# Two output products moved between the memory attention steps, and the second half of the output projection begun with half its rows for three tiles

## The chip, the cores and the metric

The kernel runs on the 8 cores of one Trainium2 chip. Each core works on its own 256 prompt tokens and one sample sequence of 8 tokens; the cores don't exchange data, each computes what it needs of the tokens ahead of its own. The metric is the device time of one execution on its slowest core, in microseconds.

## The reference, cut to what matters

One layer, whose normalised input feeds three groups of heads side by side; their outputs are concatenated (width 2048 = 16 blocks of 128 rows) and go through one output projection. The stage that the change touches is memory attention (4 heads of 128 into 256 memory tokens) and that projection:

```python
kv = rms_norm(mem, g_mem) @ w_mem_kv                 # mk, mv: keys and values of the memory tokens
s = einsum('bthd,bshd->bhts', qx, mem_k) * 128**-0.5
p = softmax(s, axis=-1)
y_xa = einsum('bhts,bshd->bthd', p, mem_v).reshape(B, T, 512) * silu(z_x)
y = concatenate([y_ml, y_cv, y_xa], axis=-1) @ w_out  # 1024 + 512 + 512 rows into 1024 features
x = x + y                                             # then a final rms_norm
```

Prompt tokens attend to keys and values computed from `mem_prompt`, sample tokens to given ones.

## The kernel before, in words

Every product is feature-major: 128 output features on the partitions, the core's 264 tokens along the free axis. Each float32 operand is split into a high part and a low part (`split_product`, lines 594 to 596: high x high, high x low, low x high), so one block of 128 x 128 weights costs three matmuls, and a product over 8 blocks (`KD`) costs 24.

`plan()` writes one list of jobs, `JOBS`. Each engine's program walks this same list in order and emits, at each job, its own part of it with semaphore waits in front; so the list sets the order on every engine. TensorE does the products (`ft`: a projection; `xa_scores`, `xa_turn`: transposes of the probabilities, `xa_out`: their product with the values; `out`: an output product). ScalarE takes high parts out of PSUM, does the exponentials (`xa_scores`, lines 1083 and 1086) and the scaling by the reciprocal sum (`xa_probs`, lines 1093 and 1094). VectorE takes the low parts (`ktl` line 1372, `mvl` line 1378, `ptl` line 1485), the reductions of the softmax (lines 1472 to 1475), the reciprocal (line 1481), the gating of an `xa_out` into `y` (line 1492) and the residual sum `rs` (line 1503).

Weights come as units of 128 x 8 x 128 (512 KB): SP loads a unit into one of three raw buffers (line 438, after the low half of the unit three earlier is done), ScalarE copies the high half (`sth`, line 906), and VectorE (line 1153) or GpSimd (line 540) subtracts to get the low half (`stl`). The halves go into one of three slots (`STREAM`); ScalarE first waits until the product that used the slot three units earlier is done (`stream_used`). `PREP` says at which job each unit is handled, on all engines ahead of the job's own part: two units ahead in the stream or `LEAD` = 9 jobs ahead, whichever is later. A `mv` product needs two units at once.

Products of `ft`, `xa_scores`, `xa_turn`, `xa_out` write to a ring of four PSUM banks; each takes the next group number g and bank 4 + g mod 4, and TensorE waits (`begin`) until group g - 4 in that bank is freed. Output products write to bank f mod 4 instead, for feature tile f, in two halves of 8 blocks: half 0 reads the blocks of `OUT_ROWS[0]`, half 1 those of `OUT_ROWS[1]` (blocks 10, 11, 6, 7, then 12 to 15, which are the memory attention's). The halves accumulate in the bank. After half 1 of tile f the squares of tile f - 1 (`sqo`, ScalarE line 1120) are summed by a matmul with ones (line 864), for the final norm. `y_split` jobs copy parts of `y` (`Y_PARTS`: half, first block in it, range of blocks of `y`) into high and low parts (lines 1115 and 1497).

Before the change the last stage runs, from the second `xa_turn` on:

```python
("xa_turn", 1), ("xa_probs", 2), ("xa_scores", 3), ft("mv", 0), ("xa_probs", 3), ("out", 2, 0), ("xa_out", 0), ("xa_turn", 2), ft("mv", 1),
("xa_out", 1), ("xa_turn", 3), ("y_split", 2), ("xa_out", 2), ("y_split", 3), ("xa_out", 3), ("y_split", 4), ("out", 3, 0)
```

and then `("out", f, 1)` for f = 0 to 3, both halves for f = 4 to 7, and `final`. The units are handled at these jobs: `w_out` (2,0) and both units of `mv` 1 at `ft("mv", 0)` and `("out", 2, 0)`; `w_out` (3,0) and (0,1) at `ft("mv", 1)`; (1,1) at `("out", 3, 0)`; and one at each following job.

Of the kernel before, what the change touches and what calls it, by code (L numbers as in the profile page):

```python
# [26 lines left out]
KD = D // P  # L27
# [8 lines left out]
H = 4  # L36
# [12 lines left out]
RAW, STREAM, XRAW = 3, 3, 3  # L49

OUT_ROWS = ((0, 1, 2, 3, 4, 5, 8, 9), (10, 11, 6, 7, 12, 13, 14, 15))
Y_PARTS = ((0, 0, 0, 6), (0, 6, 8, 10), (1, 0, 10, 12), (1, 2, 6, 8), (1, 4, 12, 16))
RING = 4
LEAD = 9

# [1 line left out]
def plan():  # L57


    def ft(*name):  # L60
        return ("ft",) + name

    jobs = []
# [24 lines left out]
    for h in range(1, H):  # L88
# [9 lines left out]
        if h == H - 1:  # L98
# [4 lines left out]
    h = H - 1  # L103
# [2 lines left out]
             ft("qx", 1), ("inter", h), ("mem_split",), ft("qx", 2), ("intra", h), ("den", h), ("update", h), ("out", 1, 0), ("gated", h),  # L106
             ft("mk", 0), ("square", h), ft("mk", 1), ("xa_scores", 0), ("norm", h), ft("mk", 2), ("xa_probs", 0), ("xa_scores", 1),
             ("root", h), ft("qx", 3), ("xa_turn", 0), ("xa_probs", 1), ("xa_scores", 2), ("rows", h), ft("mk", 3), ("xa_turn", 1),
             ("xa_probs", 2), ("xa_scores", 3), ft("mv", 0), ("xa_probs", 3), ("out", 2, 0), ("xa_out", 0), ("xa_turn", 2), ft("mv", 1),
             ("xa_out", 1), ("xa_turn", 3), ("y_split", 2), ("xa_out", 2), ("y_split", 3), ("xa_out", 3), ("y_split", 4), ("out", 3, 0)]  # L110
    jobs += [("out", f, 1) for f in range(4)] + [("out", f, half) for f in range(4, KD) for half in range(2)] + [("final",)]

    groups_of = {"own": 1, "own_gates": 1, "gate_sums": 1, "gate_max": 1, "gate_spread": 1, "own_columns": 1, "ft": 1, "turn": 3, "scores": 4,
# [1 line left out]
    groups, g = [], 0  # L115
# [6 lines left out]
    stream = []  # L122
    for j, job in enumerate(jobs):
        if job[:2] == ("ft", "mv"):
            stream += [(j, ("mv", 2 * job[2])), (j, ("mv", 2 * job[2] + 1))]
        elif job[0] == "ft" and job[1] not in "kv":
            stream.append((j, job[1:]))
        elif job[0] == "out":
            stream.append((j, ("w_out",) + job[1:]))
    prep = [[] for _ in jobs]  # L130
    tiles = [(j, job) for j, job in enumerate(jobs) if job[0] == "pre"]
# [3 lines left out]
    prep[0] += [("square", 1), ("x", 1), ("square", 2)]  # L135
    for s, (j, name) in enumerate(stream):
        at = max(stream[s - 2][0], j - LEAD) if s >= STREAM else jobs.index(("pre", 0, 9 + s))
        prep[at].append(("w", name, s))
    for p, (j, job) in enumerate(tiles):
        if p >= 2:  # L140
# [36 lines left out]
def group_of(*job):  # L177

    return GROUPS[JOBS.index(job)][0]
# [36 lines left out]
def build_program():  # L216
# [20 lines left out]
    at = [low]  # L237
# [139 lines left out]
    def freed(g):  # L377
        return S[f"ring{g % RING}_freed"]
# [185 lines left out]
    def _(pe):  # L564
# [51 lines left out]
        for j, job in enumerate(JOBS):  # L616
            kind, gs = job[0], GROUPS[j]
            if kind == "own":
                out = begin(gs[0])
# [7 lines left out]
            elif kind == "gate_sums":  # L627

                out = begin(gs[0])
# [5 lines left out]
            elif kind == "gate_max":  # L635
                out = begin(gs[0])
                pe.wait_ge(S["pmax_ready"], 1)
                pe.transpose(out[0:H, 0:P], pmax[:, :], ident[:, :]).then_inc(filled(gs[0])[0], 1)
            elif kind == "gate_spread":
                out = begin(gs[0])  # L640
                pe.wait_ge(S["pdiag_ready"], 1)
                pe.matmul(out[:, 0:H], ones[0:H, :], pdiag[:, :], start=True, stop=True).then_inc(filled(gs[0])[0], 1)
            elif kind == "own_gates":
                out = begin(gs[0])
# [191 lines left out]
            elif kind == "xa_out":  # L836
                h = job[1]
                out = begin(gs[0])
                wait_freed(group_of("ft", "mv", h // 2))
                for g in GROUPS[JOBS.index(("xa_turn", h))]:  # L840
                    wait_freed(g)
                for st in range(2):
                    c = slice(XD * h, XD * (h + 1))
                    split_product(out[:, 0:OWN], (mvh[:, st, c], mvl[:, st, c]), (pth[:, h % 2, st, :], ptl[:, h % 2, st, :]), st == 0, st == 1)
                for st in range(2):
                    m = pe.matmul(out[:, OWN:N], mvd[:, st, c], pts[:, h % 2, st, :], start=st == 0, stop=st == 1, skip_group_check=True)
                m.then_inc(filled(gs[0])[0], 1)
            elif kind == "out":

                f, half = job[1:]  # L850
                out = bank[f % 4]
                weights = stream(("w_out", f, half))
                if half == 0:
                    wait(pe, S["res_ready"], f - 3)
                for k, a in enumerate(OUT_ROWS[half]):
                    if f == 0:
                        pe.wait_ge(S["y_low"], 1 + next(n for n, (_, _, first, end) in enumerate(Y_PARTS) if first <= a < end))
                    m = split_product(out[:, 0:N], (weights[0][:, k, :], weights[1][:, k, :]), (yh[half][:, k, :], yl[half][:, k, :]),
                                      half == 0 and k == 0, half == 1 and k == KD - 1)
                m.then_inc(S["out_projected"], 1)  # L860
                if f and half:
                    out = begin(group_of("final")) if f == 1 else ring(group_of("final"))
                    pe.wait_ge(S["out_squared"], f)
                    pe.matmul(out[:, 0:N], ones[:, :], sqo[:, (f - 1) % 2, :], start=f == 1, stop=False).then_inc(S["out_summed"], 1)
            elif kind == "final":
                pe.wait_ge(S["out_squared"], KD)
                pe.matmul(ring(gs[0])[:, 0:N], ones[:, :], sqo[:, (KD - 1) % 2, :], start=False, stop=True).then_inc(filled(gs[0])[0], 1)

    @block.scalar
    def _(act):  # L870
# [56 lines left out]
        for j, job in enumerate(JOBS):  # L927
# [176 lines left out]
            elif kind == "y_split":  # L1104
# [4 lines left out]
                    act.wait_ge(*filled(group_of("ft", "mv", 1)))  # L1109
                if job[1] == 3:  # L1110
                    act.wait_ge(*stepped("rows", H - 1))
                if job[1] == 4:
                    g = group_of("xa_out", H - 1)
                    act.wait_ge(freed(g), g // RING + 1)
                act.activation(yh[half][:, k:k + b - a, :], y[:, a:b, :], ACT.Copy).then_inc(S["y_high"], 1)
            elif kind == "out" and job[2] == 1:
                f = job[1]
# [484 lines left out]
```

## Time and profile before

| | us |
|---|---|
| runs of the kernel before: median (lowest to highest) | 795.6 (793.58 to 869.57) |
| the profiled execution, its own time | 794.16 |
| its span on the slowest core, core 5 | 792.4 |
| spans of the other seven cores | 783.8 to 790.5 |

The span runs from the first to the last instruction that the profiler recorded on a core; the execution's own time is 1.8 us longer. All rows below are of this execution and, where no other core is named, of core 5. Times in a timeline are microseconds from the start of that core's span. An engine's busy time counts its instructions; matmuls overlap, so the distance from one start to the next is the cost of one, and an idle time in brackets at the end of a row is what the engine stood still ahead of it, with the instruction that ended it.

### The profile page before, as it was taken

What the parts mean: (1) busy time and instruction counts of PE and PEld (TensorE: products, weight loads), DVE (VectorE), ACT (ScalarE), POOL (GpSimd) and SP (SyncE); (2) the same over time, 40 slices, a digit from 0 to 9 for tenths busy, and PEclk for the clock granted to TensorE, in tenths of its full rate; (3) what the DMA queues carried; (4) which work ended last, traced back from release to release, by engine and by line L of the source; (5) the groups of instructions that cost most, each with busy time, mean ns of one, the idle gap of its engine ahead of it and who ended that gap; (6) DMA issues with size and microseconds to landing.
All of it is one profiled execution on the core that took longest, in us unless ns stands there. A gap on an engine that the chain in (4) does not pass through costs nothing.

```text
span 792.4 us, 13094 instructions; the slowest of 8 cores (783.8 to 792.4 us)
## 1 busy us (share of the span) xinstructions
PE 734.8 (93%) x4657; PEld 657.6 (83%) x4657; DVE 399.1 (50%) x672; ACT 315.9 (40%) x604; POOL 229.8 (29%) x119
## 2 busy tenths in 40 slices
PE   0999999897889999999999999999999999989994
PEld 0787888897878888889888889889888899978893
DVE  3475461546686436353654454464364335752433
ACT  3453541356434413424532343443234145264551
POOL 4332231234262221204621211351120034333240
PEclk9999999999999999999999999999999998999997
DMA  8221430246432321126331203743220323454441
GB/s 244 92 68 58 156 107 1 81 129 191 134 133 81 118 69 54 53 84 223 107 110 51 80 27 111 250 160 107 80 81 28 102 102 116 125 171 126 156 133 55
DMA packets 25895, 86.21 MB, mean 109 GB/s; under 512 B 3304, under 2 KB 4328, under 8 KB 25704
## 3 DMA queue, kind: packets, MB, share of 16 engines
q1 hardware_dynamic: 25240, 85.08, 33.5%
q8 instruction: 38, 0.62, 0.3%
q10 hardware_dynamic: 592, 0.30, 0.2%
q14 instruction: 25, 0.20, 0.1%
HBM read 81.12 MB, written 4.25 MB: 108 GB/s over the span
## 4 chain that ended last, share of the span: by engine, by line
PE 79%; DVE 8%; issue 4%; ACT 4%; DMA 4%; POOL 1%; DVEq 0%; ACTq 0%; SPq 0%; POOLq 0%
PE bank L594 24%; PE bank L596 23%; PE bank L595 23%; DMA raw<-w_all 2%; DMA xraw<-x_pre 2%; DVE kl L1185 1%; DVE kvl L1153 1%; ACT sth L906 1%; PE bank L588 1%; PE bank L589 1%; DVE stl L1153 1%; PE bank L746 1%; PE bank L803 1%; POOL xraw L508 1%; PE bank L771 1%
## 5 line engine op out<-in xcount | busy, mean ns | idle before, releaser
L508 POOL TENSOR_TENSOR xraw<-xraw,cols 128x1024 f32<-128x1024 f32 x56 | 120.2, 2148 | 279.7 <-DMA xraw<-x_pre 211.0
L594 PE MATMUL bank<-kvh,xth 128*128 128x512 f32 x448 | 178.9, 399 | 20.2 <-DVE kvl L1153 20.0
L596 PE MATMUL bank<-kvh,xtl 128*128 128x512 f32 x448 | 176.1, 393 | 0.0
L595 PE MATMUL bank<-kvl,xth 128*128 128x512 f32 x448 | 176.0, 393 | 0.0
L540 POOL TENSOR_TENSOR stl<-raw,sth 128x1024 fp32r<-128x1024 f32 x33 | 81.4, 2467 | 230.4 <-ACT sth L906 230.4
L594 PEld LDWEIGHTS bank<-kvh,xth 128*128 128x128 f32 x448 | 85.0, 190 | 37.6 <-issue 21.4
L594 PE MATMUL bank<-xnh,sth 128*128 128x264 f32 (+1 forms) x384 | 113.4, 295 | 0.0
L596 PE MATMUL bank<-xnh,stl 128*128 128x264 f32 (+1 forms) x384 | 111.7, 291 | 0.0
L595 PE MATMUL bank<-xnl,sth 128*128 128x264 f32 (+1 forms) x384 | 111.3, 290 | 0.0
L596 PEld LDWEIGHTS bank<-kvh,xtl 128*128 128x128 f32 x448 | 84.9, 190 | 18.7
L595 PEld LDWEIGHTS bank<-kvl,xth 128*128 128x128 f32 x448 | 85.1, 190 | 16.4
L1162 DVE TENSOR_TENSOR xtl<-xraw,xth 128x1024 fp32r<-128x1024 f32 x56 | 72.4, 1293 | 51.9 <-ACT xth L916 50.2
L923 ACT ACTIVATE kh<-bank,wcol 128x256 fp32r<-128x256 f32 x42 | 19.9, 474 | 173.2 <-PE bank L596 173.2
L906 ACT ACTIVATE sth<-raw 128x1024 fp32r<-128x1024 f32 x72 | 75.5, 1052 | 27.2 <-PE bank L596 21.8
L1185 DVE SCALAR_TENSOR_TENSOR kl<-bank,wcol,kh 128x256 fp32r<-128x256 f32 x42 | 20.3, 483 | 115.6 <-ACT vh L925 115.6
L1153 DVE TENSOR_TENSOR stl<-raw,sth 128x1024 fp32r<-128x1024 f32 x39 | 59.8, 1533 | 36.7 <-ACT sth L906 35.8
L594 PEld LDWEIGHTS bank<-xnh,sth 128*128 128x128 f32 x384 | 75.1, 196 | 1.1 <-issue 1.0
L595 PEld LDWEIGHTS bank<-xnl,sth 128*128 128x128 f32 x384 | 74.9, 195 | 0.1
L596 PEld LDWEIGHTS bank<-xnh,stl 128*128 128x128 f32 x384 | 74.6, 194 | 0.0
L916 ACT ACTIVATE xth<-xraw 128x1024 fp32r<-128x1024 f32 x56 | 59.2, 1056 | 17.5 <-POOL xraw L508 17.5
L594 PE MATMUL bank<-vh,kh 128*128 128x258 f32 x112 | 32.5, 290 | 12.0 <-DVE vl L1188 12.0
L594 PE MATMUL bank<-yh,sth 128*128 128x264 f32 x128 | 39.0, 305 | 0.9 <-DVE yl L1497 0.7
(369 smaller groups left out, 1362.5 us busy)
## 6 DMA issues: line engine op xcount, KB each, us to landing
raw<-w_all SPq DMA_DIRECT2D x87, 512.0 KB, 4.4
xraw<-x_pre SPq DMA_DIRECT2D x56, 512.0 KB, 3.8
xo<-x_own SPq DMA_DIRECT2D x2, 532.0 KB, 7.0
xres<-x_own SPq DMA_DIRECT2D x1, 1056.0 KB, 7.7
y_out<-rs SPq DMA_DIRECT2D x4, 264.0 KB, 2.8
c<-C_start SPq DMA_DIRECT2D x4, 258.0 KB, 5.2
C_own_out<-Cf SPq DMA_DIRECT2D x4, 258.0 KB, 3.5
C_smp_out<-c SPq DMA_DIRECT2D x4, 258.0 KB, 3.5
```

Of the source, the lines that this page charges most:

```text
L508: pool.tensor_tensor(r, r, gmain.unsqueeze(2).broadcast_to([P, KD, P]), ALU.mult).then_inc(S["x_scaled"], 1)
L540: pool.tensor_tensor(lo, raw_of(n), hi.bitcast(F32), ALU.subtract).then_inc(low_done(n)[0], 1)
L588: pe.matmul(out, wgs[:, k, :], xth[:, i % 2, k, :], start=k == 0, stop=False, skip_group_check=True)
L594: pe.matmul(out, lhs[0], rhs[0], start=first, stop=False, skip_group_check=True)
L595: pe.matmul(out, lhs[0], rhs[1], start=False, stop=False, skip_group_check=True)
L596: return pe.matmul(out, lhs[1], rhs[0], start=False, stop=last, skip_group_check=True)
L906: act.activation(halves(n)[0], raw_of(n), ACT.Copy).then_inc(S["w_high"], 1)
L916: act.activation(xth[:, p % 2], xraw[:, p % XRAW], ACT.Copy).then_inc(S["x_high"], 1)
L923: act.activation(kh[:, s, :], of[:, 0:HD], ACT.Identity, scale=wcol[:, i, h:h + 1]).then_inc(S["kv_high"], 1)
L1153: dve.tensor_tensor(lo, raw_of(n), hi.bitcast(F32), ALU.subtract).then_inc(low_done(n)[0], 1)
L1162: dve.tensor_tensor(xtl[:, p % 2], xraw[:, p % XRAW], xth[:, p % 2].bitcast(F32), ALU.subtract).then_inc(S["x_low"], 1)
L1185: dve.scalar_tensor_tensor(kl[:, s, :], of[:, 0:HD], wcol[:, i, h:h + 1], kh[:, s, :].bitcast(F32), ALU.mult, ALU.subtract).then_inc(S["kv ...
```

## The change

The job list of the last stage is reordered: `("out", 2, 0)` goes ahead of `ft("mv", 0)`, the scores of head 3 behind it, `xa_turn` 2 ahead of `xa_out` 0, the probabilities of head 3 behind `ft("mv", 1)`, and `("out", 3, 0)` ahead of the last two `xa_out`. The last part of `Y_PARTS` is cut in two. Three new jobs `("begun", f)`, f = 0 to 2, do the first four blocks of half 1 of tile f, whose weight unit is now handled for them; `("out", f, 1)` does the other four blocks for these tiles. Two units get a given job for their handling. In the new list the units stand as follows: `mv` 0 at `ft("mk", 3)`, its second unit at `("out", 2, 0)`, the units of `mv` 1 at `ft("mv", 0)` and `("xa_scores", 3)`, `w_out` (3,0) at `ft("mv", 1)`, (0,1) at `("y_split", 2)`, (1,1) at `("out", 3, 0)`, (2,1) at `("xa_out", 3)`, (3,1) at `("begun", 1)`, (4,0) at `("begun", 2)`, (4,1) at `("out", 3, 1)`. The groups of the ring are now `mv` 0: 157, scores of head 3: 158 and 159, turn 2: 160 and 161, `xa_out` 0: 162, `mv` 1: 163, `xa_out` 1: 164, turn 3: 165 and 166, `xa_out` 2 and 3: 167 and 168; before they were scores 157 and 158, `mv` 0 159, `xa_out` 0 160, turn 2 161 and 162, the rest the same.

```diff
--- before.py
+++ after.py
@@ -49,7 +49,7 @@
 RAW, STREAM, XRAW = 3, 3, 3
 
 OUT_ROWS = ((0, 1, 2, 3, 4, 5, 8, 9), (10, 11, 6, 7, 12, 13, 14, 15))
-Y_PARTS = ((0, 0, 0, 6), (0, 6, 8, 10), (1, 0, 10, 12), (1, 2, 6, 8), (1, 4, 12, 16))
+Y_PARTS = ((0, 0, 0, 6), (0, 6, 8, 10), (1, 0, 10, 12), (1, 2, 6, 8), (1, 4, 12, 14), (1, 6, 14, 16))
 RING = 4
 LEAD = 9
 
@@ -106,8 +106,9 @@
              ft("qx", 1), ("inter", h), ("mem_split",), ft("qx", 2), ("intra", h), ("den", h), ("update", h), ("out", 1, 0), ("gated", h),
              ft("mk", 0), ("square", h), ft("mk", 1), ("xa_scores", 0), ("norm", h), ft("mk", 2), ("xa_probs", 0), ("xa_scores", 1),
              ("root", h), ft("qx", 3), ("xa_turn", 0), ("xa_probs", 1), ("xa_scores", 2), ("rows", h), ft("mk", 3), ("xa_turn", 1),
-             ("xa_probs", 2), ("xa_scores", 3), ft("mv", 0), ("xa_probs", 3), ("out", 2, 0), ("xa_out", 0), ("xa_turn", 2), ft("mv", 1),
-             ("xa_out", 1), ("xa_turn", 3), ("y_split", 2), ("xa_out", 2), ("y_split", 3), ("xa_out", 3), ("y_split", 4), ("out", 3, 0)]
+             ("xa_probs", 2), ("out", 2, 0), ft("mv", 0), ("xa_scores", 3), ("xa_turn", 2), ("xa_out", 0), ft("mv", 1), ("xa_probs", 3),
+             ("y_split", 2), ("xa_out", 1), ("y_split", 3), ("xa_turn", 3), ("out", 3, 0), ("xa_out", 2), ("y_split", 4), ("xa_out", 3), ("y_split", 5)]
+    jobs += [("begun", f) for f in range(3)]
     jobs += [("out", f, 1) for f in range(4)] + [("out", f, half) for f in range(4, KD) for half in range(2)] + [("final",)]
 
     groups_of = {"own": 1, "own_gates": 1, "gate_sums": 1, "gate_max": 1, "gate_spread": 1, "own_columns": 1, "ft": 1, "turn": 3, "scores": 4,
@@ -125,7 +126,9 @@
             stream += [(j, ("mv", 2 * job[2])), (j, ("mv", 2 * job[2] + 1))]
         elif job[0] == "ft" and job[1] not in "kv":
             stream.append((j, job[1:]))
-        elif job[0] == "out":
+        elif job[0] == "begun":
+            stream.append((j, ("w_out", job[1], 1)))
+        elif job[0] == "out" and not (job[2] and job[1] < 3):
             stream.append((j, ("w_out",) + job[1:]))
     prep = [[] for _ in jobs]
     tiles = [(j, job) for j, job in enumerate(jobs) if job[0] == "pre"]
@@ -135,6 +138,7 @@
     prep[0] += [("square", 1), ("x", 1), ("square", 2)]
     for s, (j, name) in enumerate(stream):
         at = max(stream[s - 2][0], j - LEAD) if s >= STREAM else jobs.index(("pre", 0, 9 + s))
+        at = {("mv", 3): jobs.index(("xa_scores", 3)), ("w_out", 2, 1): jobs.index(("xa_out", 3))}.get(name, at)
         prep[at].append(("w", name, s))
     for p, (j, job) in enumerate(tiles):
         if p >= 2:
@@ -845,18 +849,22 @@
                 for st in range(2):
                     m = pe.matmul(out[:, OWN:N], mvd[:, st, c], pts[:, h % 2, st, :], start=st == 0, stop=st == 1, skip_group_check=True)
                 m.then_inc(filled(gs[0])[0], 1)
-            elif kind == "out":
-
-                f, half = job[1:]
+            elif kind == "begun" or kind == "out":
+
+                f, half = (job[1], 1) if kind == "begun" else job[1:]
                 out = bank[f % 4]
                 weights = stream(("w_out", f, half))
                 if half == 0:
                     wait(pe, S["res_ready"], f - 3)
                 for k, a in enumerate(OUT_ROWS[half]):
+                    if half == 1 and f < 3 and (k < KD // 2) != (kind == "begun"):
+                        continue
                     if f == 0:
                         pe.wait_ge(S["y_low"], 1 + next(n for n, (_, _, first, end) in enumerate(Y_PARTS) if first <= a < end))
                     m = split_product(out[:, 0:N], (weights[0][:, k, :], weights[1][:, k, :]), (yh[half][:, k, :], yl[half][:, k, :]),
                                       half == 0 and k == 0, half == 1 and k == KD - 1)
+                if kind == "begun":
+                    continue
                 m.then_inc(S["out_projected"], 1)
                 if f and half:
                     out = begin(group_of("final")) if f == 1 else ring(group_of("final"))
@@ -1109,9 +1117,10 @@
                     act.wait_ge(*filled(group_of("ft", "mv", 1)))
                 if job[1] == 3:
                     act.wait_ge(*stepped("rows", H - 1))
-                if job[1] == 4:
-                    g = group_of("xa_out", H - 1)
-                    act.wait_ge(freed(g), g // RING + 1)
+                if job[1] >= 4:
+                    for h in (2 * job[1] - 8, 2 * job[1] - 7):
+                        g = group_of("xa_out", h)
+                        act.wait_ge(freed(g), g // RING + 1)
                 act.activation(yh[half][:, k:k + b - a, :], y[:, a:b, :], ACT.Copy).then_inc(S["y_high"], 1)
             elif kind == "out" and job[2] == 1:
                 f = job[1]
```

## Rows read from the trace of the kernel before

**Rows 1.** The page, busy time, share of the span and instructions of each engine.
```profile
PE 734.8 (93%) x4657; PEld 657.6 (83%) x4657; DVE 399.1 (50%) x672; ACT 315.9 (40%) x604; POOL 229.8 (29%) x119
```

**Rows 2.** Windows: busy time of each engine in the rewritten stretch, granted clock, DMA.
```profile
core 5: us, PE busy (x) PEld busy (x) DVE busy (x) ACT busy (x) POOL busy (x), PEclk, DMA share, GB/s
710.36:755.26 44.90, 40.44 (x315) 38.67 (x313) 16.70 (x31) 21.72 (x38) 14.30 (x6) 0.96 0.42 130
```

**Rows 3.** Timeline of TensorE in that stretch: first matmul of steps (start, us, engine, line).
```profile
710.36 0.60 PE L830 MATMUL bank<-ident,pf 128*128 128x128 f32 x4
...
712.09 0.36 PE L594 MATMUL bank<-kth,qxh 128*128 128x256 f32 x1 [0.92 <-DVE ktl L1372]
...
713.50 0.39 PE L594 MATMUL bank<-sth,memh 128*128 128x256 f32 x1
...
719.66 0.36 PE L594 MATMUL bank<-yh,sth 128*128 128x264 f32 x1 [0.22 <-POOL stl L540]
...
722.83 0.36 PE L594 MATMUL bank<-pth,mvh 128*128 128x256 f32 x1
...
723.97 0.64 PE L830 MATMUL bank<-ident,pf 128*128 128x128 f32 x4
...
726.38 0.55 PE L594 MATMUL bank<-sth,memh 128*128 128x256 f32 x1 [1.55 <-DVE stl L1153]
...
737.27 0.36 PE L594 MATMUL bank<-pth,mvh 128*128 128x256 f32 x1 [1.74 <-DVE mvl L1378]
```

**Rows 4.** Timeline of TensorE on core 0: `mv` 1 begins, the next step begins.
```profile
723.56 0.36 PE L594 MATMUL bank<-sth,memh 128*128 128x256 f32 x1 [1.55 <-DVE stl L1153]
...
729.31 0.28 PE L594 MATMUL bank<-pth,mvh 128*128 128x256 f32 x1
```

**Rows 5.** Timeline of ScalarE.
```profile
708.50 1.04 ACT L906 ACTIVATE sth<-raw 128x1024 fp32r<-128x1024 f32 x1
710.62 0.38 ACT L1028 ACTIVATE kth<-bank 128x256 fp32r<-128x256 f32 x1 [1.07 <-PE bank L596]
...
712.84 0.91 ACT L1093 ACTIVATE pf<-pf,rsum 128x256 f32<-128x256 f32 x2 [1.07 <-DVE rsum L1481]
713.65 0.49 ACT L1094 ACTIVATE ps<-ps,rsum 8x256 f32<-8x256 f32 x1
...
715.40 0.20 ACT L1083 ACTIVATION_READ_ACCUMULATOR pf<-bank,mx 128x1 f32 x1
...
720.51 0.58 ACT L1031 ACTIVATE mvh<-bank 128x512 fp32r<-128x512 f32 x1
...
746.22 0.42 ACT L1120 ACTIVATE sqo<-rs 128x264 f32<-128x264 f32 x1 [2.37 <-DVE rs L1503]
```

**Rows 6.** Timelines of VectorE and GpSimd.
```profile
712.57 0.18 DVE L1481 RECIPROCAL rsum<-sums 128x3 f32<-128x3 f32 x1
713.15 0.69 DVE L1472 TENSOR_REDUCE mx<-bank 128x2 f32<-128x512 f32 x1 [0.40 <-PE bank L596]
...
722.39 0.16 DVE L1481 RECIPROCAL rsum<-sums 128x3 f32<-128x3 f32 x1
725.01 1.22 DVE L1153 TENSOR_TENSOR stl<-raw,sth 128x1024 fp32r<-128x1024 f32 x1 [2.45 <-ACT sth L906]
...
745.70 0.43 DVE L1503 TENSOR_TENSOR rs<-bank,xres 128x264 f32<-128x264 f32 x1 [1.79 <-PE bank L596]
...
717.12 2.40 POOL L540 TENSOR_TENSOR stl<-raw,sth 128x1024 fp32r<-128x1024 f32 x1 [10.51 <-ACT sth L906]
```

**Rows 7.** Windows behind waits, cores 5, 1, 2, 0: granted clock is the third number from the end.
```profile
726.38:733.61 7.23, 7.23 (x48) 7.23 (x49) 0.87 (x3) 0.00 (x0) 2.37 (x1) 0.77 0.71 198
...
733.83:738.00 4.17, 4.17 (x22) 4.17 (x23) 2.28 (x6) 0.00 (x0) 0.15 (x1) 0.59 0.68 231
...
726.47:735.00 8.53, 8.53 (x46) 8.53 (x47) 4.95 (x8) 2.04 (x2) 0.16 (x1) 0.60 0.32 116
...
732.96:737.00 4.04, 4.04 (x34) 4.04 (x35) 2.65 (x6) 0.96 (x1) 0.17 (x1) 1.00 0.71 248
```

**Rows 8.** The page, DMA issues: KB each, us from issue to landing.
```profile
raw<-w_all SPq DMA_DIRECT2D x87, 512.0 KB, 4.4
```

## The prediction

> **What bounds the kernel now.** I read the busy shares of the page first: TensorE is busy for 93% of the span, VectorE as the next for 50% [rows 1], so time is won or lost where TensorE stands still or is clocked down. Next I asked the windows for the stretch that the change rewrites: on the slowest core (core 5) from the first transposes of `("xa_turn", 1)` to the first matmul of `("out", 4, 0)`. It lasts 44.90 us, in 40.44 of them TensorE is busy [rows 2]; the 4.46 that are left are four waits. TensorE's timeline names them in its brackets, with what ended each: 0.92 for `ktl` ahead of the scores of head 3, 0.22 for `stl` ahead of `("out", 2, 0)`, 1.55 for `stl` ahead of `mv` 1, 1.74 for `mvl` ahead of `("xa_out", 2)` [rows 3].
>
> There is a fifth loss. The `mv` 1 product after the 1.55 wait takes 7.23 us at a granted clock of 0.77, partly at the lower of the two levels [rows 7]; the same product on core 0, at full clock, takes 729.31 - 723.56 = 5.75 us [rows 4]. That is 1.48 us. So without waits and at full clock the stretch is 40.44 - 1.48 = 38.96 us of TensorE work. The change adds and removes no matmul, so this term stays, and the question is only what the waits are in the new order.
>
> **Part 1: `("out", 2, 0)` ahead of `mv` 0, scores of head 3 behind it.** I put t = 0 at 710.36 (start of `xa_turn` 1) and walk the engines' lists, with lengths taken from the timeline. A turn takes 726.38 - 1.55 - 723.97 = 0.86, an output product 722.83 - 719.66 = 3.17, an `xa_out` 723.97 - 722.83 = 1.14, the scores 713.50 - 712.09 = 1.41 [rows 3]. The 0.92 (ktl) goes, since `("out", 2, 0)` stands there and its weight unit takes the early place that `mv` 0 had. TensorE has finished it at t = 0.86 + 3.17 = 4.0.
>
> What is late next is the second weight unit of `mv` 0. Its high half is now listed on ScalarE at `("out", 2, 0)`, behind the probabilities of head 2. Those start at 712.84 and end with the `ps` row at 713.65 + 0.49, so t = 3.8 [rows 5]. Then the split: 1.04 on ScalarE [rows 5], 0.1 handover, 1.22 on VectorE, and TensorE 0.15 after that (stl 725.01 + 1.22 = 726.23, matmul 726.38) [rows 3, 6]: 3.8 + 1.04 + 0.1 + 1.22 + 0.15 = 6.3. **Wait A: 6.3 - 4.0 = 2.3 us**, with the scores no longer there to fill it.
>
> **Part 2: `xa_turn` 2 ahead of `("xa_out", 0)`, `mv` 3's load tied to the scores.** `mv` 0 ends at 6.3 + 5.75 = 12.05, scores at 13.45, turn 2 at 14.3. The group numbers shift: `xa_out` 0 is now group 162 and takes bank 162 mod 4 = 2 of the ring, and the group before it in that bank is 158, the scores of head 3. That bank is freed by the second exponential of those scores on ScalarE, and this needs VectorE's reductions. Queued ahead of the reduction on VectorE are `mvs`, `mvl` and the low half of `mv` 3, since `mv` 3 is split at that job and its slot is that of `mv` 0. A product's result reaches ScalarE 0.26 after the next step could start (kth 710.62 against 710.36) [rows 3, 5]: mvh at 12.3. VectorE is through with mvs and mvl 1.88 after mvh (722.39 - 720.51) [rows 5, 6]: 14.2; low half of `mv` 3 to 15.4; from the reduction's start to the end of the second accumulator read is 715.60 - 713.15 = 2.45 [rows 5, 6]: 17.85; TensorE at 18.0. **Wait B: 18.0 - 14.3 = 3.7 us.** Before, `xa_out` 0 had a bank that was long free.
>
> **Part 3: probabilities of head 3 behind `mv` 1.** `xa_out` 0 to 19.15, `mv` 1 to 24.9, `xa_out` 1 to 26.05. Before, those probabilities ran beside the output product and were long done at turn 3. Now they are listed behind `mvh` and `mvl` of `mv` 1: mvh 25.15, the reciprocal 1.88 later at 27.05, the first probabilities 0.27 after it (712.57 to 712.84) and 1.30 long to the end of `ps` (712.84 to 714.14) [rows 5, 6]: 28.6, TensorE 28.75. **Wait C: 2.7 us** ahead of turn 3. The old 1.74 for `mvl` goes: `xa_out` 2 comes behind `("out", 3, 0)`, at 32.8. So does the 1.55, as `mv` 3 is low at 15.4 and `mv` 1 starts at 19.15.
>
> **Part 4: the begun halves.** Turn 3, `("out", 3, 0)` and two `xa_out` end at 35.1. The last quarter of `y` (rows 14 and 15) then takes one product on VectorE, a copy on ScalarE and a subtraction on VectorE, some 2.3 us with handovers: 37.4. The three begun halves (3 x 1.6 = 4.75, half of 3.17 each) cover that to 39.8, so I cost this at nothing; without the cover it would be 2.3. Their weights are three units, as many as the ring has slots, low at about 36.7 at the latest, ahead of the third begun half at 38.3. The extra part splits one copy and one subtraction in two, beside the begun halves: nothing. The next units, `w_out` (3,1) and (4,0), can be split only when `("out", 0, 1)` (41.4) and `("out", 1, 1)` (43.0) have freed their slots, and ScalarE's list has both splits at the begun jobs, ahead of the square of tile 0. TensorE wants that square at the end of `("out", 1, 1)`. Split (4,0): 43.25 to 44.3. On VectorE the residual of tile 0 waits behind the low half of (3,1), 42.8 to 44.0; the square starts 0.52 after the residual (745.70 to 746.22) and lasts 0.42 [rows 5, 6]: 44.95, TensorE 45.1. **Wait D: 2.1 us.** From `("out", 3, 1)` on the order is the old one.
>
> The weight loads wait on SP for the low half three units earlier. The tightest is `mv` 3, which waits for the low half of `mv` 0: the split at 708.50 with 2.4 us of GpSimd behind it [rows 5, 6], so t = 1.7, and its own split comes at 12.9, 11 us later, against about 4 us from issue to landing [rows 8]. I cost the loads at nothing. The stores of the memory keys and values now stand behind two more loads on SP, and nobody waits for them. GpSimd's list holds only low halves here, in the order in which they are needed.
>
> **The sum.** Waits A to D are 2.3 + 3.7 + 2.7 + 2.1 = 10.8, in place of 4.46, and the 1.48 of the lower clock is counted apart: 38.96 + 10.8 = 49.8 against 44.90, or 4.9 more. The profiled execution took 794.16 (span 792.4 and 1.8 around it), 1.4 below the median of 795.6: 794.16 + 4.9 = 799.0 at full clock throughout. No row shows the four new waits themselves. A handover may be off by 0.3 either way, over four waits 1.2; none can fall below nothing, and if all were hidden the stretch would be 38.96, 5.9 less than before. I take the walk's value since each of its terms is a row of the same instruction on the same tile.
>
> **The clock.** Rows show three falls in or behind this stretch's waits on eight cores: `mv` 1 on core 5 (0.77 over 7.23 us), behind the 1.74 wait on core 1 (0.59 over 4.17) and on core 2 (0.60 over 8.53) [rows 7]. At half clock a 0.59 over 4.17 us loses 4.17 x 0.41 = 1.7, core 5 lost 1.48, core 2 3.4. So a fall costs about 1.5, and in this stretch it came on 3 cores of 8; the other five stood at 1.00, core 0 as one of them [rows 7]. With waits more than doubled I take one on the slowest core, between none and two (0 to 3.0): 799.0 + 1.5 = 800.5. The Trainium skill says (TensorE: Matmul & The Clock Gate, Part 1: The HAM clock gate) that the throttled state is the default and that sustained activity is what releases it, which speaks against any change that lengthens idle times. The rows bear that out only in part: the same waits left most cores at the full clock. By the rule in its plain form every one of the longer waits would be followed by a slow stretch; as a case of its own it is the second rival below.
>
> **The rivals.** (1) *The small jobs overtake.* A and D hang on ScalarE taking a weight split in list order ahead of, or behind, a short job. Should both be hidden (4.4 us), the sum is 799.0 - 4.4 = 794.6, no change. For it: ScalarE is busy 40%. Against: the list is in order on each engine and the wait for a slot stands in it. (2) *TensorE falls to the lower level behind each of the four waits*: 799.0 + 4 x 1.5 = 805.0. For it: the waits grow to 2 and 3.7 us. Against: behind the 1.74 wait core 0 kept 1.00 [rows 7], and so did five others. (3) *Faster: the softmax of head 3 stays clear of `mv`.* If the exponentials free bank 2 and the probabilities are ready before TensorE asks, B and C (6.4) go, 10.8 - 6.4 = 4.4 takes the place of 4.46 + 1.48 = 5.94, and the time is 794.16 - 1.5 = 792.6. It decides from B and C together under 1.5 us. Against: the scores stand behind `mv` 0 on TensorE, and VectorE's list has 3 us of work ahead of the reduction.
>
> **How the numbers follow.** Forecast 0.70, of its own range 797.8 (no fall, handovers short) to 803.2 (two falls, handovers long); rival 2 0.13; rival 1 0.12; rival 3 0.05. The range goes from 795.0, close to rival 1, to 804.5, close to rival 2; about half of each lies outside, with rival 3 some 0.18. A measurement tells 2% from no change, here 16 us, and no case reaches that: slower by more 0.02 (several cores falling for long), faster by more 0.01, within 0.97.
>
> **What would show it.** Right: four idle times of TensorE of 2 to 4 us, ended by VectorE's `stl` ahead of `mv` 0, by ScalarE's `pf` read ahead of `xa_out` 0, by `ps` ahead of turn 3 and by `sqo` ahead of the sum of tile 0; none ahead of `mv` 1 or `xa_out` 2; the stretch about 50 us. Wrong: `xa_out` 0 without a wait (B), turn 3 without one (C), a wait of `("out", 0, 1)` on `yl`, or a stretch under 45 us.

## The result, and the profile after

The changed kernel takes 804.3 us (median of five runs, 803.5 to 805.4) against 795.6 before: slower, by a ratio of 1.012 with a 95% interval of 1.0097 to 1.0144, which is 7.7 to 11.5 us. Some executions, such as the one of 869.57 us before, are over 1.5% longer than others of their kernel, and all ratios leave them out. The forecast was 800.5, 4.9 above the median before. Direction and places were as forecast, the size was not: the ratio puts the changed kernel at about 805, just above the range.

The profiled execution of the changed kernel took 803.78 us; its slowest core is core 6 with a span of 802.2. First the windows on that core: the whole stretch from turn 1 to the first matmul of `("out", 4, 0)`, which [rows 2] show for before, then five pieces of it: four from the end of a wait to a later step, and the fourth from the start of the begun halves. The third number from the end is the granted clock.

```profile
core 6: us, PE busy (x) PEld busy (x) DVE busy (x) ACT busy (x) POOL busy (x), PEclk, DMA share, GB/s
707.80:765.25 57.45, 46.48 (x315) 44.53 (x313) 19.85 (x32) 22.03 (x39) 13.97 (x6) 0.85 0.37 111
...
714.01:721.13 7.12, 7.12 (x48) 7.12 (x49) 0.00 (x0) 0.00 (x0) 2.08 (x1) 0.78 0.51 150
727.34:737.31 9.97, 9.97 (x58) 9.97 (x59) 1.11 (x3) 1.54 (x2) 2.37 (x1) 0.66 0.15 53
741.18:747.89 6.71, 6.71 (x30) 6.35 (x31) 5.22 (x6) 3.95 (x6) 2.38 (x1) 0.51 0.26 54
750.11:757.63 7.52, 7.52 (x62) 7.31 (x61) 2.21 (x4) 1.71 (x2) 2.40 (x1) 1.00 0.79 267
759.67:765.25 5.58, 5.58 (x43) 5.42 (x43) 1.30 (x2) 2.77 (x6) 1.62 (x1) 1.00 0.61 191
```

The stretch has grown from 44.90 to 57.45 us. (The profiled time has grown by 9.6 only, as core 6 comes to the stretch at 707.80 and core 5 did at 710.36.) TensorE has the same matmuls as before, but its busy time has grown too, from 40.44 to 46.48. So two things have been added: idle time (57.45 - 46.48 = 10.97, before 4.46), and slower matmuls. The pieces show where: `mv` 0 behind the first wait at a clock of 0.78, `xa_out` 0 and `mv` 1 behind the second at 0.66, turn 3 and the product (3,0) behind the third at 0.51, which is the lower of the two levels (1.2 GHz) all the way. The begun halves and the end of the stretch stand at 1.00.

The timeline of TensorE in that stretch shows the waits; it answers to [rows 3].

```profile
707.80 0.60 PE L834 MATMUL bank<-ident,pf 128*128 128x128 f32 x4
...
714.01 0.55 PE L598 MATMUL bank<-sth,memh 128*128 128x256 f32 x1 [2.30 <-DVE stl L1162]
...
723.52 0.26 PE L838 MATMUL bank<-ident,ps 8*128 8x8 f32 x2 [0.41 <-DVE mvl L1387]
...
727.34 0.55 PE L598 MATMUL bank<-pth,mvh 128*128 128x256 f32 x1 [3.56 <-ACT ps L1094]
...
741.18 1.08 PE L834 MATMUL bank<-ident,pf 128*128 128x128 f32 x4 [2.66 <-ACT ps L1102]
...
759.67 0.68 PE L872 MATMUL bank<-sqo,ones 128*128 128x264 f32 x2 [2.04 <-ACT sqo L1129]
...
765.25 0.48 PE L598 MATMUL bank<-yh,sth 128*128 128x264 f32 x1
```

These are waits A, B, C and D, each at its forecast place. The four old waits of [rows 3] are gone. How wait B comes about stands in the timelines of VectorE and ScalarE:

```profile
722.70 0.68 DVE L1387 TENSOR_TENSOR mvl<-bank,mvh 128x512 fp32r<-128x512 f32 x1
723.29 1.22 DVE L1162 TENSOR_TENSOR stl<-raw,sth 128x1024 fp32r<-128x1024 f32 x1
724.43 0.68 DVE L1481 TENSOR_REDUCE mx<-bank 128x2 f32<-128x512 f32 x1
...
726.67 0.20 ACT L1091 ACTIVATION_READ_ACCUMULATOR pf<-bank,mx 128x1 f32 x1
726.77 0.45 ACT L1094 ACTIVATE ps<-bank,mx 8x256 f32<-8x256 f32 x1
727.12 0.18 ACT L1094 ACTIVATION_READ_ACCUMULATOR ps<-bank,mx 8x1 f32 x1
```

VectorE takes `mvl`, then the low half of the unit of `mv` 1, and only then the reduction of the scores, without an idle moment between them; 2.4 us after its start the second exponential is through (read at 726.67 to 726.87), which frees the bank. The bracket names the exponential of the sample rows, 0.43 later, but the semaphore waits in TensorE's own queue tell otherwise: on core 6 the wait on the bank is passed at 726.91 to 726.96, and the three that the code puts behind it end at 727.07, 727.17 and 727.28, the last of them before the sample rows are read out at 727.30. So the releaser is the one that the prediction named, and the rest, up to 727.34, is the queue stepping through waits that were already met.

Over the eight cores of the two profiled executions (stretch: turn 1 to (4,0); waits: TensorE's idle time in it; a fall: a piece behind a wait with a granted clock under 1.00):

| | before | after |
|---|---|---|
| stretch, mean (range), us | 44.9 (44.2 to 47.3) | 54.7 (52.7 to 57.6) |
| waits, mean | 5.1 | 11.4 |
| busy, mean (range) | 39.8 (39.0 to 42.1) | 43.3 (40.8 to 46.5) |
| cores with a fall behind A, B, C, D | | 3, 8, 5, 1 |

Of the 9.8 us that the mean stretch gained, 6.3 are waits and 3.5 are a slower clock. Cores 0, 1 and 6 fell behind all of A, B and C and are the three slowest. On 0 and 6 (46.4 and 46.5 us busy) the falls behind B lasted longer than on core 1: from the end of B to the start of C the clock was 0.70 over 11.2 us on core 6, and 0.82 over 9.7 on core 1.

### The profile page after: what moved, and what is told of

The parts are those of the page before. It is cut to its first block, busy times and chain, and to the rows that moved or that the text cites. A ratio compares the mean times of both kernels' runs of the same rounds, so it can differ in the third digit from the quotient of the medians.

```text
span 802.2 us, 13104 instructions; the slowest of 8 cores (791.3 to 802.2 us)
## 1 busy us (share of the span) xinstructions
PE 738.1 (92%) x4657; PEld 660.9 (82%) x4657; DVE 401.5 (50%) x673; ACT 316.1 (39%) x605; POOL 229.0 (29%) x119
## 4 chain that ended last, share of the span: by engine, by line
PE 78%; DVE 8%; DMA 4%; issue 4%; ACT 4%; POOL 1%; DVEq 0%; SPq 0%; ACTq 0%; POOLq 0%
PE bank L598 24%; PE bank L600 23%; PE bank L599 23%; DMA raw<-w_all 2%; DMA raw_late<-w_all 1%; DVE kl L1194 1%; ACT sth L914 1%; DVE kvl L1162 1%; DMA xraw<-x_pre 1%; PE bank L592 1%; PE bank L593 1%; DVE stl L1162 1%; PE bank L750 1%; PE bank L807 1%; PE bank L775 1%
## 5 line engine op out<-in xcount | busy, mean ns | idle before, releaser
L512 POOL TENSOR_TENSOR xraw<-xraw,cols 128x1024 f32<-128x1024 f32 x56 | 117.1, 2093 | 282.2 <-DMA xraw<-x_pre 216.0
L544 POOL TENSOR_TENSOR stl<-raw,sth 128x1024 fp32r<-128x1024 f32 x33 | 83.4, 2531 | 239.2 <-ACT sth L914 239.2
L1171 DVE TENSOR_TENSOR xtl<-xraw,xth 128x1024 fp32r<-128x1024 f32 x56 | 75.4, 1346 | 50.9 <-ACT xth L924 49.2
L1162 DVE TENSOR_TENSOR stl<-raw,sth 128x1024 fp32r<-128x1024 f32 x39 | 58.0, 1486 | 38.1 <-ACT sth L914 37.2
L598 PE MATMUL bank<-yh,sth 128*128 128x264 f32 x128 | 39.1, 306 | 0.7 <-DVE yl L1506 0.7
```

What stands on the lines that cost most here:

```text
L512: pool.tensor_tensor(r, r, gmain.unsqueeze(2).broadcast_to([P, KD, P]), ALU.mult).then_inc(S["x_scaled"], 1)
L544: pool.tensor_tensor(lo, raw_of(n), hi.bitcast(F32), ALU.subtract).then_inc(low_done(n)[0], 1)
L598: pe.matmul(out, lhs[0], rhs[0], start=first, stop=False, skip_group_check=True)
L1162: dve.tensor_tensor(lo, raw_of(n), hi.bitcast(F32), ALU.subtract).then_inc(low_done(n)[0], 1)
L1171: dve.tensor_tensor(xtl[:, p % 2], xraw[:, p % XRAW], xth[:, p % 2].bitcast(F32), ALU.subtract).then_inc(S["x_low"], 1)
```

## The experiments

Two theories were set against each other. Theory 1: TensorE's idle time lowers its clock, so the new waits cost twice. Theory 2: the clock falls (or matmuls are slow) for another reason, and the waits are only beside it. All ratios are to the kernel before, run on the same chip, and a difference in us between two kernels is the difference of their ratios times 795.6. Stretch, waits and busy are means over the eight cores of one profiled execution. The last column rests on all the runs that the ratio compares: a core's whole span times what its mean granted clock is short of 1.00, averaged over cores and runs (standard error 0.2 to 0.7 us; e6 1.4, e8 1.2). For the kernel before it was 12.2, 13.2 and 12.3 in the three sets of runs.

| kernel | ratio (95%) | stretch | waits | busy | lost to the clock |
|---|---|---|---|---|---|
| changed kernel | 1.012 (1.0097 to 1.0144) | 54.7 | 11.4 | 43.3 | 15.4 |
| e1_busy | 1.0067 (1.0045 to 1.0089) | 52.1 | 3.7 | 48.5, 66 matmuls more | 11.1 |
| e2_early_unit | 1.011 (1.0063 to 1.0157) | 53.9 | 9.2 | 44.7 | 17.3 |
| e3_probs_early | 1.0061 (1.004 to 1.0081) | 51.6 | 9.2 | 42.4 | 13.0 |
| e4_late_units | 1.0104 (1.0068 to 1.0139) | 53.7 | 10.7 | 43.0 | 14.9 |
| e5_before_busy | 0.997 (0.9946 to 0.9993) | 44.2 | 0.2 | 44.0, 38 matmuls more | 10.1 |
| e6_begun_only | 1.0078 (1.0041 to 1.0114) | 50.8 | 8.2 | 42.7 | 15.3 |
| e7_new_order | 0.9935 (0.991 to 0.9959) | 41.9 | 2.8 | 39.2 | 11.0 |
| e8_no_begun | 1.0101 (1.0055 to 1.0147) | 52.8 | 9.7 | 43.1 | 16.0 |
| e9_busy_all | 1.0056 (1.0037 to 1.0074) | 51.1 | 1.8 | 49.3, 82 matmuls more | 10.1 |
| e10_busy_one | 1.0087 (1.0068 to 1.0107) | 53.5 | 7.6 | 45.9, 28 matmuls more | 13.8 |
| e11_order_only | 0.9936 (0.9915 to 0.9956) | 42.3 | 3.0 | 39.3 | 10.1 |
| e12_new_order_again | 0.995 (0.9933 to 0.9966) | 42.0 | 2.7 | 39.4 | 9.9 |

**e1_busy and e9_busy_all: fill the waits with matmuls.**

```diff
+        def keep_busy(count):
+            for _ in range(count):
+                pe.matmul(bank[3][:, 0:OWN], yh[0][:, 0, 0:P], yh[0][:, 1, 0:OWN], start=True, stop=True, skip_group_check=True)
...
+            keep_busy({("ft", "mv", 0): 17, ("xa_out", 0): 28, ("xa_turn", 3): 21}.get(job, 0))
```

> The changed kernel with 66 extra matmuls (256 columns, into output bank 3 before it is begun, results unused) issued where TensorE stands still: 17 ahead of mv 0, 28 ahead of xa_out 0, 21 ahead of turn 3; the waits themselves stay. Theory 1 (idle time lowers the clock): the stretch from turn 1 to the product (4,0) falls from 57.5 us on the slowest core to 50 to 51, its granted clock is 1.00 nearly throughout, and the time is 804.3 - 6 = 798, within 2. Theory 2 (the clock falls for another reason, such as the load of the whole chip, or the matmuls are slow through contention): stretch still 56 to 58 or longer, time 804 or more.

Measured: 1.0067, some 4 us less than the changed kernel, though TensorE does 66 matmuls more. The granted clock is 1.00 behind A, B and C on every core, and the stretch is 51.0 to 52.8. What is left over 51 is a fall behind wait D, which stayed idle, on five of eight cores: 7.1 us instead of 5.6 to the end of the stretch. e9 fills that one as well, with 16 matmuls ahead of the sum of tile 0 (into the bank of `xa_out` 2).

> As the kernel with 66 extra matmuls in waits A to C, and 16 more in wait D (into the bank that the last but one xa_out has left). With 66, five of eight cores still had a slow stretch of 1.6 us behind D, the only idle time left. Theory 1: now none, 51.0 to 51.3 us from turn 1 to the product (4,0) on all eight cores, and 0.5 to 1.5 less than with 66, 799.5. Theory 2: some cores still at 52.6.

Measured: 50.9 to 51.3 us on all eight cores and a ratio of 1.0056, 5 us less than the changed kernel. The window of e9's stretch on its slowest core:

```profile
710.03:761.01 50.98, 49.14 (x396) 47.06 (x395) 20.87 (x32) 21.95 (x39) 14.21 (x6) 1.00 0.38 125
```

The waits are all still there; only TensorE isn't idle in them: the sum behind D starts 45.4 us after turn 1 here and 47.2 on core 2 of the changed kernel, which fell once, behind B. About 51 us is what the waits alone make of the stretch, and 54.7 what waits and clock make of it. That is theory 1, and theory 2 falls for these places.

**e5_before_busy: the same in the kernel before**, with 13, 12 and 13 matmuls in its three long waits.

> The kernel before, with 38 extra matmuls (256 columns, into output bank 3 before it is begun, results unused) in its three long waits: 13 ahead of the scores of head 3, 12 ahead of mv 1, 13 ahead of xa_out 2. Theory 1 (idle time lowers the clock): no core shows a slow stretch behind these waits, so the cores that lost 1.5 to 3.1 us there get it back: 0 to 2 us less on the slowest core, 793 to 795. Theory 2: no less, or more by what the matmuls cost where a wait was shorter, 795 to 796.

Measured: 0.997, the interval just below 1. All eight cores stand at 44.0 to 44.3 us, where before they ran from 44.2 to 47.3: the falls of [rows 7] don't come. The stretch on its slowest core (3):

```profile
706.87:751.15 44.28, 43.90 (x352) 41.87 (x351) 17.21 (x31) 22.31 (x39) 14.36 (x6) 1.00 0.47 142
```

With TensorE kept busy in both, the change costs 6.9 us of stretch (51.1 against 44.2) and 6.8 us of time (1.0056 against 0.997): that is what the added waits cost where the clock doesn't fall.

**e2_early_unit: wait A undone.**

```diff
-        at = {("mv", 3): ...
+        at = {("mv", 1): jobs.index(("xa_turn", 1)), ("mv", 3): ...
```

(`("mv", 1)` is here the name of a unit, the second of product `mv` 0.)

> The changed kernel with the second unit of mv 0 handled one job earlier than in it, at turn 1, ahead of the probabilities of head 2. The walk: wait A falls from 2.3 us to under 0.3. Theory 1: the slow stretch behind it (mv 0 took 7.1 us for 5.75) goes too, so 2.3 + 1.4 = 3.7 less, 800.6. Theory 2: 2.0 to 2.3 less and the clock as before, 802.

Wait A falls to 0.4 to 0.5 us, as walked, but the ratio is 1.011. Its interval (1.0063 to 1.0157, from three runs) is too wide to exclude the 2.0 to 2.3 us of theory 2, and just reaches the 3.7 of theory 1; the profile shows a miss for both, as the mean stretch is only 0.8 shorter. The windows of core 5, its slowest, for the stretch and for the piece behind wait B:

```profile
709.27:763.35 54.08, 44.90 (x314) 42.93 (x313) 20.62 (x32) 22.56 (x40) 14.79 (x6) 0.87 0.42 124
725.66:736.69 11.03, 11.03 (x68) 10.94 (x68) 1.36 (x4) 2.14 (x3) 2.37 (x1) 0.71 0.18 55
```

Behind B the clock falls on all eight cores in both kernels, here to 0.71 to 0.75 over 10.5 to 11 us on each, in the changed kernel to anything from 0.82 over 9.7 to 0.70 over 11.2 (a mean loss of 3.0 us against 2.3); and behind C on seven instead of five. The mean busy time rises from 43.3 to 44.7 while the waits fall by 2.2, and over all runs the clock's loss rises from 15.4 to 17.3. What the wait gave up, the clock mostly took.

**e10_busy_one: only wait B filled** (28 matmuls), to see whether each fall belongs to its own wait.

> The changed kernel with 28 extra matmuls in wait B alone (the longest, 3.56 us); A, C and D idle as they were. Behind B all eight cores lost 1.6 to 3.1 us. Theory 1a (each fall belongs to the wait ahead of it): mv 1 behind B runs at full clock on all cores, the falls behind A and C stay as frequent, mean stretch 54.7 - 2 = 52.7, time 802. Theory 1b (what counts is the idle time of the whole stretch, so a fall spared at one place comes at the next, as when wait A was taken away and the time stayed at 804): mean stretch 54 to 55, time 803.5 to 804.5.

Measured: 1.0087, about 2.6 us less (some 802.5), with a mean stretch of 53.5 us: between the two sub-theories in both. The stretch on its slowest core (3), and the piece from the end of C to the start of D:

```profile
706.84:759.99 53.15, 45.48 (x343) 43.39 (x341) 19.91 (x32) 22.46 (x40) 14.90 (x6) 0.94 0.41 124
735.94:752.34 16.40, 16.40 (x110) 15.84 (x110) 8.32 (x11) 6.71 (x9) 5.23 (x2) 0.80 0.55 161
```

No core falls behind B any more, but behind C now all eight do (0.80 to 0.89 in that piece; five in the changed kernel). So a filled wait spares its own fall, and part of it seems to come back at the next idle time: over all runs the clock's loss falls by 1.6, where the changed kernel's profile had lost 2.3 behind B. The counts are of one profile each: e4 and e8, which leave A to C as they are, fell behind C on six and four cores, so 7 (e2) and 8 stand outside what chance did there, but not by much.

**e3_probs_early: wait C undone.**

```diff
-... ("xa_out", 0), ft("mv", 1), ("xa_probs", 3), ...
+... ("xa_out", 0), ("xa_probs", 3), ft("mv", 1), ...
```

> The changed kernel with the probabilities of head 3 listed ahead of mv 1, as one edit. The walk: wait C (2.66 us ahead of turn 3) falls to nothing. Theory 1: with it the slow stretch behind it goes (turn 3 and the product (3,0) took 6.7 us for 4.0), so 2.7 + 2.5 = 5.2 less, 799. Theory 2: 2.7 less, 801.6.

Measured: 1.0061, 4.7 us less, near to theory 1's number; in its one profile the mean stretch is 3.1 shorter, 2.2 of it waits. The list of waits of TensorE in the stretch, on its slowest core (7), has no entry ahead of turn 3 any more (the columns: sum in us, count, longest):

```profile
PE bank L598 <- ACT ps L1094: 3.6, 1, 3.6
PE bank L598 <- DVE stl L1162: 2.5, 1, 2.5
PE bank L872 <- ACT sqo L1129: 2.0, 1, 2.0
PE bank L598 <- DVE pts L1497: 0.6, 1, 0.6
PE bank L838 <- DVE mvl L1387: 0.4, 1, 0.4
```

So the place of one ScalarE job in the list was worth half of the whole loss.

**e4_late_units: wait D undone** by two more entries, `("w_out", 3, 1): jobs.index(("out", 1, 1))` and `("w_out", 4, 0): jobs.index(("out", 2, 1))`.

> The changed kernel with the units (3,1) and (4,0) handled at the jobs (1,1) and (2,1), behind the squares of tiles 0 and 1, instead of at the begun jobs. The walk: wait D falls from 2.04 us to nothing, but (3,1) may then be late for its product by 0.5 to 1.0, so 1.0 to 1.5 less, 803. No slow stretch stands behind D, so both theories say the same here.

Measured: 1.0104, 1.3 us less, not clear of the changed kernel. D didn't go, it moved: 1.4 us now stand ahead of the sum of tile 1, because VectorE has the low half of (3,1) ahead of the residual of tile 1. Rows of D in the changed kernel (core 6), then of e4 (core 2):

```profile
757.44 1.23 DVE L1162 TENSOR_TENSOR stl<-raw,sth 128x1024 fp32r<-128x1024 f32 x1 [4.36 <-ACT sth L914]
758.58 0.77 DVE L1512 TENSOR_TENSOR rs<-bank,xres 128x264 f32<-128x264 f32 x2
759.10 0.42 ACT L1129 ACTIVATE sqo<-rs 128x264 f32<-128x264 f32 x1 [0.32 <-DVE rs L1512]
...
758.27 1.22 DVE L1163 TENSOR_TENSOR stl<-raw,sth 128x1024 fp32r<-128x1024 f32 x1 [1.98 <-ACT sth L915]
759.41 0.76 DVE L1513 TENSOR_TENSOR rs<-bank,xres 128x264 f32<-128x264 f32 x2
759.93 0.42 ACT L1130 ACTIVATE sqo<-rs 128x264 f32<-128x264 f32 x1 [1.76 <-DVE rs L1513]
760.50 0.68 PE L873 MATMUL bank<-sqo,ones 128*128 128x264 f32 x2 [1.39 <-ACT sqo L1130]
```

In both it is VectorE's list that decides, the low half ahead of the residual; ScalarE stands idle for the residual each time (0.32 and 1.76).

**e6_begun_only and e8_no_begun: one half of the change each.** e6 is the kernel before with the begun halves only (the `begun` lines of the diff, on the old job list); e8 is the changed kernel without them.

> The kernel before with only the begun halves added (the order of the memory attention and of the products (2,0) and (3,0), and the five parts of y, as before). The walk: wait D appears, 2.0 us, and the third begun half may wait some 0.7 for its unit, so 2 to 2.7 more than before, 797; if the clock falls behind D on the slowest core, 1.5 more, 798.5. Rival (the begun halves are free): 795.

> The changed kernel without the begun halves: products (0,1), (1,1), (2,1) whole, (2,1)'s unit where the rule puts it; the rest as changed, the six parts of y too. The walk: wait D goes (2.0 us), and the product (0,1) itself runs 2.4 us before it asks for the last part of y, ready 2.3 us behind the last xa_out, so nothing takes its place: 2 us less, 802. Rival (the prediction's sentence that the cover is worth 2.3): as long as the changed kernel, 804 to 804.5.

e6 measured 1.0078, some 6 us over the kernel before and more than expected. Wait D is there with 2.04 us, and the begun half of tile 2 waits 0.8 to 0.9 for its unit; that is 3.0 of waits. Its runs scatter (797.7 to 808.6, interval 1.0041 to 1.0114). The rest of the 5.9 us that its mean stretch gained is clock, and not all of it is the edit's: behind D the clock falls on six of eight cores, as here on core 3 (first the stretch, then the piece behind D), but five cores also fell behind the old waits of [rows 3], which the edit left as they were, against three in the profile of the kernel before; on core 3 the larger loss is there:

```profile
705.98:758.28 52.30, 44.19 (x314) 41.92 (x313) 17.48 (x31) 22.21 (x39) 14.27 (x6) 0.90 0.40 127
751.12:758.28 7.16, 7.16 (x42) 6.86 (x43) 1.66 (x2) 2.75 (x6) 1.62 (x1) 0.76 0.50 149
```

e8 measured 1.0101, 1.5 us less than the changed kernel (intervals overlap); its mean stretch is 1.9 shorter. D is gone, and the last part of `y` costs at most 0.4 us ahead of the product (0,1), on the cores where it shows. So in this order the begun halves cost two and earn next to nothing: a product that asks for the last blocks last is its own cover.

**e7_new_order: the pieces put in another order.**

```diff
-             ("xa_probs", 2), ("out", 2, 0), ft("mv", 0), ("xa_scores", 3), ("xa_turn", 2), ("xa_out", 0), ft("mv", 1), ("xa_probs", 3),
-             ("y_split", 2), ("xa_out", 1), ("y_split", 3), ("xa_turn", 3), ("out", 3, 0), ("xa_out", 2), ("y_split", 4), ("xa_out", 3), ("y_split", 5)]
+             ("xa_probs", 2), ("out", 2, 0), ("xa_scores", 3), ("xa_probs", 3), ft("mv", 0), ("xa_turn", 2), ("out", 3, 0), ("xa_out", 0), ft("mv", 1),
+             ("y_split", 2), ("xa_out", 1), ("xa_turn", 3), ("y_split", 3), ("xa_out", 2), ("xa_out", 3), ("y_split", 4), ("y_split", 5)]
...
+        at = {("mv", 1): jobs.index(("xa_turn", 1)), ("w_out", 3, 0): jobs.index(("xa_scores", 3)), ("mv", 2): jobs.index(("xa_turn", 2)),
+              ("mv", 3): jobs.index(("xa_turn", 2)), ("w_out", 0, 1): jobs.index(ft("mv", 1)), ("w_out", 1, 1): jobs.index(("xa_out", 1)),
+              ("w_out", 2, 1): jobs.index(("xa_out", 2)), ("w_out", 3, 1): jobs.index(("out", 1, 1)),
+              ("w_out", 4, 0): jobs.index(("out", 2, 1))}.get(name, at)
```

Besides, the low halves of `w_out` (0,1) to (3,1) go to GpSimd and that of (4,0) to VectorE.

> A new order out of the pieces: scores and probabilities of head 3 behind the product (2,0) and ahead of mv 0, turn 2 and the product (3,0) between mv 0 and xa_out 0, the last two xa_out ahead of the begun halves, units handled where ScalarE has nothing short behind them. The walk: four waits of under 0.6 us each, stretch 40.5 to 41.5 on every core, no slow stretch in it under theory 1, so 794.5 - 44.6 + 41 = 790 to 791. Theory 2: the clock falls as often as in the changed kernel, 4 us longer, 794 to 795.

> The new order with the begun halves once more, on the same chip as the one without them: 791.5, stretch 41.9 on all cores, as in its first run; faster than the kernel before by 3 to 5 us.

It beats both kernels: 0.9935 in the first set of runs, 0.995 in the second, each against its own runs of the kernel before. In the first profile all eight cores need 41.9 to 42.1 us, with 39.1 to 39.2 busy: no fall at all. The list of waits of its slowest core (7) and the window of its stretch:

```profile
PE bank L603 <- POOL stl L549: 1.3, 1, 1.3
PE bank L603 <- DVE mvl L1392: 0.8, 1, 0.8
PE bank L603 <- DVE stl L1167: 0.6, 1, 0.6
```

```profile
709.87:751.79 41.92, 39.12 (x315) 37.29 (x313) 20.67 (x30) 22.00 (x40) 17.43 (x7) 1.00 0.47 152
```

The walk had four waits under 0.6; one is 1.3, since GpSimd's low half of (3,1) takes 2.4 us, and one 0.8 to 0.9. In the second profile one core of eight fell once (0.88 over 13.9 us, 1.6 lost) behind the 0.8 wait, and so did one of e11's. Both falls begin 1.6 to 1.7 us after TensorE had resumed, and what brought them isn't shown.

**e11_order_only: that order without the begun halves.** The units (3,1) and (4,0) go back to the places and engines that the rule gives them.

> The new order of the memory attention without the begun halves: products (0,1), (1,1), (2,1) whole, units (3,1) and (4,0) where the rule puts them. The walk: the 1.27 us ahead of the product (3,1) goes, the product (0,1) may wait 0.4 for the last part of y: stretch 41 in place of 41.9, 1 us less than with the begun halves, 790.5. Rival (the begun halves earn something here): 791.5 to 792.5.

Measured: 0.9936, against 0.995 for e12 beside it: no difference that the intervals show. The 1.3 went, but 1.7 us came ahead of the last blocks of (0,1), for `yl`, on seven of eight cores (0.4 was expected): in this order the last two `xa_out` stand right ahead of the product. Here the begun halves do cover something, and pay about the same for it.

## Why the prediction missed

**The walk of the waits held.** Forecast against core 6, and over all eight cores: A 2.3 against 2.30 (2.29 to 2.54), B 3.7 against 3.56 and 0.41 for `mvl` just ahead of it, C 2.7 against 2.66 (2.66 to 2.69), D 2.1 against 2.04 on every core; the sum 10.8 against 10.97 (10.97 to 11.91; the higher ones have 0.72 for `pts` ahead of the last `xa_out`, which the walk left out). The `yl` of the last part was covered, as forecast, and no wait of TensorE there ended with a load. Reading each engine's list in order, with lengths from the trace before, gave four waits that didn't exist yet to 0.2 us each on that core.

**The step that failed is the clock's term.** It was set at one fall of 1.5 us on the slowest core, between none and two. Measured: 46.48 us busy against 38.96 of work, 7.5 us on core 6 and 4.3 us in the mean of eight (43.3 - 39.0). Behind B every core fell, and on the slowest a fall cost up to 3 us instead of 1.5. The reasoning was a count: behind waits of 1.55 and 1.74 us three cores of eight had fallen, so one fall on the slowest seemed fair for waits of 2 to 3.7. It went wrong in three ways. One of its own three rows, core 2's, had lost 3.4 us, and the term took 1.5. The count came from one execution: behind the same waits five cores fell in e6. And it was made at shorter and fewer waits, while the metric takes the worst of eight draws, not a typical one.

**The time came nearer than the sum deserved.** The forecast stretch was 49.8 + 1.5 = 51.3 us and core 6 took 57.45, 6.1 more; the profiled time was only 3.3 above the forecast. Most of the difference is chance: the sum started from core 5, which came to the stretch 2.6 us later than core 6 did after the change. On the other side, it started from an execution 1.4 us below the median; from the median the same terms give 802.0. The stretch with its waits and no falls, 51 us in e9 (49.8 in the walk), would have been a forecast of 799, which fits a TensorE that isn't idle: e9 ran at a ratio of 1.0056, about 800.

**The second rival was nearest.** It had a fall behind each wait and 805.0, at a chance of 0.13; the changed kernel had falls behind three of the four on its two slowest cores, longer ones, and none there behind D, so its number fits better than its mechanism. The Trainium skill's rule (TensorE: Matmul & The Clock Gate, Part 1: The HAM clock gate), that the half clock is the default state and that activity is what releases it, was weighed as borne out in part. The trace of e9, where 82 useless matmuls hold eight cores at 1.00, agrees with it. That every long wait is followed by a slow stretch is still too much: in the changed kernel five cores kept 1.00 behind A (2.3 to 2.5 us) and seven behind D.

**The other rivals.** Nothing overtook in the lists (rival 1), and the softmax of head 3 stayed behind `mv` (rival 3): rival 1 needed A and D hidden, rival 3 B and C, and all four are there.

**The begun halves were costed wrongly in one sentence.** "Without the cover it would be 2.3": without them it is 0.4 (e8), since the product itself covers. With D they cost two, as forecast.

**What stays open.** How likely a fall is behind a wait of a given length. The same wait D of 2.04 us was followed by one on 1 core of 8 in the changed kernel, on 5 in e1 and on 6 in e6; e2 and e10 suggest that what happens at one wait shifts what happens at the next. The profiles give the falls, not the reason for their choice.

## What to carry to other kernels

Where the busiest engine is TensorE, price a wait on it at its own length plus the slow stretch behind it: here 6.3 us of new waits came with 3.5 us of lower clock in the mean, and more on the core that decides. Before moving a product, walk every engine's list in order past the moved job, as the short job behind a split (a square, a set of probabilities, a reduction) is what comes late; one job put one place earlier in the list (e3) returned half of the loss. A useless matmul in an unavoidable wait is a cheap test of what the clock costs there.

## What the runs showed of the hardware that was not expected

More work can be less time: 82 extra matmuls of 256 columns took 5 us off the changed kernel, 38 took about 2 off the kernel before. And taking away 2.2 us of waits (e2) shortened the mean stretch by 0.8 only, as the clock's loss behind the next wait rose from 2.3 to 3.0 us in the mean, and behind the one after it seven cores fell instead of five. The same kernel's same waits are followed by falls on other cores, and on more or fewer of them, from one execution to the next, so a count from one profile is a single draw.
